# ScalarE's side step in the feed-forward, moved ahead of the split of a down-projection tile

## What was changed

In ScalarE's loop over the four up tiles of a group, the step of the first tick is issued ahead of `down_high(g, x)`, and no longer behind it. Nothing is added or left out, and the other engines' programs stay as they are.

```diff
@@ -2088,8 +2088,8 @@
             for x in range(FT):
                 t = KT + FT * g + x
                 more = t + 2 < TILES or part == 0
+                beside(tick + 2 * x)
                 down_high(g, x)
-                beside(tick + 2 * x)
                 if g == 0 and x == 0:
                     split_high(act, t + 2)
                     n0 = 5 * part
```

## The program it belongs to

```python
def hybrid_layer(x, p, gla_fn, attn_fn, lambda_init):
    h = rmsnorm(x, p['norm_mix_g'])
    z = jnp.einsum('btd,de->bte', h, p['w_in'])
    ...
    S_new, o_g = gla_fn(q_g, k_g, v_g, log_a)
    ...
    o_d = attn_fn(q_d, k_d, v_d, lam)   # softmax(q1 k1) - lam * softmax(q2 k2), times v
    ...
    mix = jnp.concatenate([o_g, o_d], axis=-1)
    x = x + jnp.einsum('bte,ed->btd', mix, p['w_out'])
    h2 = rmsnorm(x, p['norm_ffn_g'])
    u = jnp.square(jax.nn.relu(jnp.einsum('btd,df->btf', h2, p['w_up'])))
    x = x + jnp.einsum('btf,fd->btd', u, p['w_down'])     # D_MODEL 1024, D_FF 4096
    return x, k_d, v_d, S_new
```

## Where the time went without the edit

| | before |
|---|---|
| time, median of 3 runs | 1470.34 us (1470.24 to 1473.73) |
| profiled execution: time, span | 1470.24 us, 1467.8 us |
| mean granted TensorE clock | 0.983 of full speed |
| TensorE matmuls busy | 1398.4 us (95%) |
| VectorE busy | 857.7 us (58%) |
| ScalarE busy | 534.2 us (36%) |
| GpSimd busy | 325.2 us (22%) |

### Its profile

The page is one execution under the profiler, slowest core; times in us unless marked ns, Lnnn a source line. Parts: engine busy times, 40 slices in busy tenths (PEclk is TensorE's granted clock), DMA queues, the critical chain, the costliest instruction groups (busy, mean ns, idle before and its releaser), DMA issues.

```text
span 1467.8 us, 23354 instructions
## 1 busy us (share of the span) xinstructions
PE 1398.4 (95%) x8649; PEld 1156.5 (79%) x8649; DVE 857.7 (58%) x1438; ACT 534.2 (36%) x980; POOL 325.2 (22%) x366
## 2 busy tenths in 40 slices
PE   6998999989999989999989999999999999999998
PEld 5766877767777767867766766667999999999998
DVE  4558768744548875679557574436355554445542
ACT  5553332314546654612224240313342333123321
POOL 2456625433413533355100000000120000000000
PEclk9999999999999999998999999999999999999999
DMA  7547744443244542456166664863342331223301
GB/s 241 166 119 216 236 146 161 133 142 116 80 135 158 166 141 65 151 155 235 63 190 229 205 213 138 314 194 116 132 149 87 115 116 59 77 96 115 115 30 59
DMA packets 115634, 211.98 MB, mean 144 GB/s; under 512 B 12665, under 2 KB 45722, under 8 KB 115522
## 3 DMA queue, kind: packets, MB, share of 16 engines
q1 hardware_dynamic: 115522, 210.50, 43.8%
HBM read 184.00 MB, written 26.46 MB: 143 GB/s over the span
## 4 chain that ended last, share of the span: by engine, by line
PE 60%; DVE 8%; ACT 4%; issue 2%; DMA 1%; SPq 1%; POOL 0%; ACTq 0%; DVEq 0%; POOLq 0%
PE ps L85 17%; PE ps L87 16%; PE ps L86 16%; PE ps L1504 2%; PE ps L2566 2%; PE ps L1467 2%; DVE uw_l L2045 1%; PE ps L1286 1%; ACT uw_h L2041 1%; DVE sd L2332 1%; DVE dl L2138 1%; PE ps L1488 1%; DMA vr<-in_cache_v 1%; PE ps L2627 0%; DVE xr L2188 0%
## 5 line engine op out<-in xcount | busy, mean ns | idle before, releaser
L85 PE MATMUL ps<-uh,dh 128*128 128x512 f32 (+2 forms) x768 | 252.2, 328 | 6.9 <-DVE xt L2206 4.2
L87 PE MATMUL ps<-uh,dl 128*128 128x512 f32 (+2 forms) x768 | 247.5, 322 | 0.0
L86 PE MATMUL ps<-ul,dh 128*128 128x512 f32 (+2 forms) x768 | 247.4, 322 | 0.0
L2343 POOL TENSOR_TENSOR kr<-kr,qb 128x512 f32<-128x512 f32 x128 | 175.5, 1387 | 117.5 <-DMA kr<-in_cache_k 113.0
L2206 DVE TENSOR_TENSOR xt<-xt,ps 128x256 f32<-128x256 f32 (+2 forms) x192 | 97.6, 512 | 163.5 <-PE ps L87 163.0
L85 PEld LDWEIGHTS ps<-uh,dh 128*128 128x128 f32 x768 | 145.9, 190 | 29.4 <-DVE xt L2206 10.5
L2056 ACT ACTIVATE dh<-raw_dn 128x1024 fp32r<-128x1024 f32 x64 | 67.2, 1050 | 247.0 <-PE ps L87 244.5
L87 PEld LDWEIGHTS ps<-uh,dl 128*128 128x128 f32 x768 | 146.0, 190 | 12.0
L86 PEld LDWEIGHTS ps<-ul,dh 128*128 128x128 f32 x768 | 146.0, 190 | 10.2
L2041 ACT ACTIVATE uw_h<-raw_up 128x1024 fp32r<-128x1024 f32 x80 | 84.6, 1058 | 178.2 <-PE ps L87 178.0
L85 PE MATMUL ps<-x2hB,uw_h 128*128 128x264 f32 (+1 forms) x512 | 145.8, 285 | 2.5 <-DVE xr L2188 1.9
(11 more groups left out here) (327 smaller groups left out, 2868.7 us busy)
## 6 DMA issues: line engine op xcount, KB each, us to landing
kr<-in_cache_k SPq DMA_DIRECT2D x128, 256.0 KB, 3.2
raw_up<-in_w_up_units SPq DMA_DIRECT2D x64, 512.0 KB, 3.6
raw_dn<-in_w_down SPq DMA_DIRECT2D x64, 512.0 KB, 4.5
vr<-in_cache_v SPq DMA_DIRECT2D x128, 256.0 KB, 3.3
raw<-in_w_in_units SPq DMA_DIRECT2D x24, 512.0 KB, 5.4
raw_up<-in_w_out_units SPq DMA_DIRECT2D x16, 512.0 KB, 3.9
xin<-in_x_prompt SPq DMA_DIRECT2D x8, 512.0 KB, 5.5
xt_scratch<-xts SPq DMA_DIRECT2D x8, 512.0 KB, 4.8
```

What stands on the lines that cost most here:

```text
L85: pe.matmul(out, lh, rh, start=first and n == 0, stop=False)
L86: pe.matmul(out, lh, rl, start=False, stop=False)
L87: ins = pe.matmul(out, ll, rh, start=False, stop=last and n == len(ks) - 1)
L2343: pool.tensor_tensor(k[:, :], k[:, :], qb[v // PAGES][:, :], ALU.mult).then_inc(k_multiplied, 1)
```

## A guess before measuring

The prediction took TensorE to bound the feed-forward. It summed 1470.34 + 2.0 (tile shown) + 1.05 (norm) + 0.5 (other attention tiles) = 1473.9, less a little for steps starting earlier: 1473.8 us, range 1470.0 to 1478.5.

## On the chip

Change in run time: +0.70%.

| | before | after |
|---|---|---|
| time, median of 6 runs each | 1470.29 us (1466.98 to 1473.73) | 1479.18 us (1475.74 to 1483.99) |
| ratio after to before, 95% interval | | 1.0070 (1.0045 to 1.0097) |
| profiled execution: time, span | 1470.24, 1467.8 us | 1478.61, 1476.4 us |
| TensorE's waits between 480 and 960 us, added up | 21.3 us | 28.8 us |
| VectorE's idle time ahead of `dl`, whole span | 21.8 us, 39 times | 41.9 us, 46 times |

The change made the kernel slower, by 8.9 us in the medians. The forecast was 1473.8 us with a range of 1470.0 to 1478.5, so the way was right and the size too small.

The account below looks back on a forecast made before the run.

Parts of the forecast that it names:

- VectorE's stand at `dl`: In up tiles with attention beside them, dh follows the exponentials; VectorE's dl and everything behind it waits for dh.
- the norm's chain: First up tile of the first group: dh falls into the chain TensorE already waits on, 1.05 us more.
- the second up tile of the second group: Attention tile shown: activation 2.2 us later, softmax mix ends about 609.65, TensorE waits about 2.0 us at its transposes.
- the sampled softmax may win or lose some tenths: Sampled softmax, named together with the recurrence: either may gain or lose some tenths of a us; no term in the sum.
- The other attention tiles: The other three up tiles with attention beside them: they have slack, estimated 0.5 us together.

## Review

### Why the prediction was right in its direction and too small in its size

**The main cause.** The high part of a down-projection tile (`dh`, 1.05 us on ScalarE) used to run while ScalarE had nothing else to do, ahead of the attention's step. Put behind the step, it comes after the exponentials of the attention's softmaxes, and VectorE, whose next instruction is the low part `dl`, stands still until it is there: 2.9 us of such idle time between 480 and 960 us before, 23.1 us after (7.7 us of it in place of waits for TensorE's up tiles, 42.5 before and 34.8 after, which cost nothing). What stands behind `dl` on VectorE, the up tile's activation first, comes later, then what ScalarE does with that, and TensorE, the engine that bounds the kernel, waits 28.8 us in that stretch and not 21.3. ScalarE's own later work in the tile is put back by the 1.05 us as well. The trace agrees with what the Trainium skill says of the queues of ScalarE and VectorE, that they are strictly first in, first out (PSUM — Partial Sum Buffer, section Engine vs sequencer instructions): VectorE took up nothing behind `dl` in the 1.66 us it waited. With `dh` in the attention tiles between the step's first copy and the exponentials, and the old order elsewhere, the kernel took 1473.21 us against 1470.83; with the whole step ahead of `dh` in the same two groups, 1478.08 against 1471.68. The excess was 2.4 and 6.4 us. In the traces, new waits put TensorE back by 2.8 us in the first case and by 4.8 in the second, so about 2.0 us came of the place behind the exponentials and 2.8 of ScalarE's 1.05 us standing in a busy stretch at all. The times differ by more than that, by 4.0 us, with intervals of 2 to 4 us either way on each; the mean granted clock, 0.9820 against 0.9821 in the first case and 0.9803 against 0.9817 in the second, would by an estimate (0.0014 of 1476 us) make 2.1 us of it.

**Right: VectorE's stand at `dl`, and the norm's chain.** The forecast said that `dh` would no longer fill an idle stretch but follow the exponentials, that `dl` and all behind it would wait, and that the norm's chain in the first tile would lose 1.05 us. The stand at `dl` came about as told, and the norm lost 0.78 us of TensorE's time, 0.27 less than the forecast's term.

**Mis-sized: the second up tile of the second group.** The forecast had the up tile's activation, which stands behind `dl`, 2.2 us late and TensorE waiting about 2.0 us, at the transposes that read the mix of the two softmaxes. TensorE lost 2.87 us there. Measured against TensorE's own progress (the tile's last transposes ahead of the activation began at 602.58 before and 607.98 after, 5.40 later), the activation should have started at 602.78 + 5.40 = 608.18 and started at 611.35: 3.2 us late. The difference is a wait of 0.42 us of ScalarE for a maximum that VectorE, late from the tile ahead, hadn't made (its exponentials came 0.52 us late), and a `dl` of 1.74 us where the row used had 1.22: it began 0.65 us before a product on GpSimd ended. And TensorE didn't wait at the transposes but at the attention product ahead of them, for ScalarE's copy of the second transposes, 2.99 us. The forecast followed the delay along VectorE to the mix and left out the way back through ScalarE: square, copy, product. The mix itself was as late, 2.9 us behind TensorE's progress (its end was at 607.45 before and 615.72 after), since it stands behind a VectorE instruction that needs ScalarE's square. With `dh` between the step's first copy and the exponentials that wait was 0.89 us, the loss 0.78, and the activation on time. So about 2.1 of the 2.9 us were VectorE's lateness through `dl`, the rest ScalarE's extra 1.05 us in a busy stretch.

**Failed: "the sampled softmax may win or lose some tenths".** The forecast put this at nothing in its sum and gave no row for it. TensorE lost 1.8 us there, in the same way as in the attention: ScalarE's step waits for an operand from VectorE, and VectorE waits at `dl` for the `dh` behind that step. With the new order in all groups but the first two, the trace has this one new wait, 1.78 us, and the kernel took 1473.72 us against 1471.68, an interval that just includes no change; the recurrence, which lies in the same groups, lost nothing that TensorE's starts show. The profile before showed the place: ScalarE idle for 1.60 us ahead of the softmax's exponential, with `dh` done ahead of it, and TensorE's sum of the softmax starting 0.06 us behind the VectorE reduction that it needs.

**The other attention tiles.** The 0.5 us forecast for the other three up tiles with attention beside them were 0.41 us with the change, and 1.2 us (0.76 and 0.41) where the new order stood in the first two groups alone.

**Left out: TensorE's clock.** The sum had no term for it. The four new waits put TensorE back by 0.8 + 0.4 + 2.9 + 1.8 = 5.9 us, and all its waits between 480 and 960 us grew by 7.5 us; the medians differ by 8.9. Runs with more half-speed time are slower: the mean granted clock was 0.9801 over all 31 runs of the kernel after and 0.9817 over 26 of the kernel before, measured apart from them. Side by side with those 26, on the same chip, the new order in the first two groups had 0.9803, that in groups 2 to 7 0.9822. A clock lower by 0.0016 over 1476 us is 2.4 us, an estimate, since the runs of after and before weren't side by side. The profiled pair shows the kind of place (windows: width, then busy time of TensorE, weight loads, VectorE, ScalarE and GpSimd, granted clock, DMA); the first line is before, the second after:

```profile
520.00:540.00 20.00, 16.59 (x89) 13.64 (x90) 16.17 (x22) 12.90 (x26) 7.36 (x7) 0.91 0.35 122
```

```profile
520.00:540.00 20.00, 15.38 (x73) 11.95 (x70) 14.11 (x19) 11.07 (x22) 5.46 (x5) 0.83 0.41 146
```

In both profiles the clock fell to the lower of its two levels, 1.2 GHz, within a wait of 3.4 us of TensorE for a copy (from 525.96 and 527.51 us on), and stayed there for 3.4 us before and 6.8 us after. That it falls in a wait is in line with the Trainium skill (TensorE: Matmul & The Clock Gate, section What's actually happening), by which the gate goes by how busy TensorE has been. That more waiting lowers the clock over a whole run is not shown: with `dh` between the copy and the exponentials TensorE waited 27.9 us in the same stretch of its profile, nearly as long as with the change, and the clock of those runs was that of the kernel before. Over the whole of the profiled pair the time at half clock differs by only 3.6 us, 3.4 of it ahead of the changed stretch, so the pair doesn't prove the clock's share either. It stays an estimate from the runs, and what lowered the clock stays open.

### What to carry to other kernels

Work that filled the idle time ahead of a blocking step cost nothing here; put behind the step it cost not only its own length but also the time for which another engine stood at the instruction that needs it. When two engines hand pieces to each other, follow a delay until it comes back to the engine that bounds the kernel, through both of them, and not only along the first. And look for all places in which the moved step waits for something, also the short ones: here a 1.60 us idle stretch ahead of one softmax step became a 1.8 us wait of TensorE. A row without an idle time can still have no slack: both places that lost most started about 0.05 us behind what they needed, and a look at when the operand was ready would have shown it.

### What the runs showed of the hardware

`dl`, VectorE's subtraction of 128x1024 values, the same instruction 64 times, took 1.20 to 2.17 us (median 1.23); where it moved, its length changed as well, 1.22 against 1.74 us in the tile shown. The traces show what goes with it. In the two profiles 14 `dl` began while an elementwise product or sum on GpSimd was running, and each of them ended 1.08 or 1.09 us after that GpSimd instruction; all 13 `dl` of over 1.3 us are among them. The tile shown after the change is one:

```profile
609.05 1.30 POOL L2343 TENSOR_TENSOR kr<-kr,qb 128x512 f32<-128x512 f32 x1 [5.30 <-DMA kr<-in_cache_k]
```

It ended at 610.35, and the `dl` that had begun at 609.69 at 611.43. No run moved the GpSimd work away, so this is a reading of the traces and not an experiment.

The same program ran from 1471.58 to 1491.53 us in the 31 runs after the change, with a mean granted clock from 0.985 to 0.973, so differences of 2 us needed the balance of TensorE's starts and couldn't be read from the times alone.
